# Retention on one Trainium2 core: the gate's product with the norm's weight and shift moves to GpSimd, and the output takes two passes instead of three

### Which function is being tuned?

```python
def _ret_output(o, gn_g, gn_b, gate, dtype):
    B, H, L, dv = o.shape
    mu = jnp.mean(o, axis=-1, keepdims=True)
    var = jnp.mean(jnp.square(o - mu), axis=-1, keepdims=True)
    on = (o - mu) * lax.rsqrt(var + EPS)
    on = jnp.transpose(on, (0, 2, 1, 3)).reshape(B, L, H * dv).astype(dtype)
    return (on * gn_g + gn_b) * jax.nn.silu(gate)
```

### What was edited?

GpSimd turns TG, for heads 0 to 2, into the whole factor of the output, and G into the whole addend: with `gn` halved once by ScalarE, TG becomes `(tanh + 1) * G * weight / 2` and G becomes `(tanh + 1) * G * shift / 2`. VectorE does the same for head 3 after that head's statistics. `gated` is then one product and one sum. The pass over TG that VectorE did in `statistics` is gone. G has two buffers, and the load of the next gate waits for other events.

```diff
-        G, TG = k.sb("G", [P, NT, RV]), k.sb("TG", [P, NT, RV])
+        G = [k.sb(f"G{b}", [P, NT, RV]) for b in range(2)]
+        TG = k.sb("TG", [P, NT, RV])
...
         @block.gpsimd
+            shape = [P, NT, RV]
             k.clear_spent(pool)
+            pool.wait_ge(S["gn_halved"], 1)
+            for h in range(HR - 1):
+                g = G[h % 2][:]
+                pool.wait_ge(S["gate_ready"], h + 1)
+                pool.tensor_tensor(TG[:], TG[:], g, ALU.mult).then_inc(S["gate_times"], 1)
+                pool.wait_ge(S["gate_times"], h + 1)
+                pool.tensor_tensor(TG[:], TG[:], g, ALU.add).then_inc(S["tg_ready"], 1)
+                pool.wait_ge(S["tg_ready"], h + 1)
+                pool.tensor_tensor(g, TG[:], bcast(gn[:, h, 1:2, :], shape), ALU.mult).then_inc(S["shift_gated"], 1)
+                pool.wait_ge(S["shift_gated"], h + 1)
+                pool.tensor_tensor(TG[:], TG[:], bcast(gn[:, h, 0:1, :], shape), ALU.mult).then_inc(S["tg_gained"], 1)
...
         @block.sync
                 if h + 1 < HR:
-                    sp.wait_ge(S["tg_ready"], h + 1)
+                    if h:
+                        sp.wait_ge(S["out_ready"], h)
                     load_gate(h + 1)
...
         @block.scalar
             def gate(h):
-                act.wait_ge(S["loaded_g"], 16 * (h + 1))
+                act.wait_ge(g_loaded[h % 2], 16 * (h // 2 + 1))
                 if h:
                     act.wait_ge(S["out_ready"], h)
-                act.activation(TG[:], G[:], ACT.Tanh, scale=0.5).then_inc(S["gate_ready"], 1)
+                act.activation(TG[:], G[h % 2][:], ACT.Tanh, scale=0.5).then_inc(S["gate_ready"], 1)
+                if h == 0:
+                    act.wait_ge(S["loaded_n"], 32)
+                    act.activation(gn[:], gn[:], ACT.Copy, scale=0.5).then_inc(S["gn_halved"], 1)
...
         @block.vector
             def statistics(h):
                 last.then_inc(S["stats_ready"], 1)
-                dve.wait_ge(S["gate_ready"], h + 1)
-                dve.scalar_tensor_tensor(TG[:], TG[:], 1.0, G[:], ALU.add, ALU.mult).then_inc(S["tg_ready"], 1)
                 dve.wait_ge(S["std_ready"], h + 1)
...
+            def last_gate():
+                h = HR - 1
+                g, shape = G[h % 2][:], [P, NT, RV]
+                dve.wait_ge(S["gate_ready"], h + 1)
+                do(dve.scalar_tensor_tensor(TG[:], TG[:], 1.0, g, ALU.add, ALU.mult))
+                do(dve.tensor_tensor(g, TG[:], bcast(gn[:, h, 1:2, :], shape), ALU.mult))
+                dve.tensor_tensor(TG[:], TG[:], bcast(gn[:, h, 0:1, :], shape), ALU.mult).then_inc(S["tg_gained"], 1)
+
             def gated(h):
                 o = O[h % 2][:]
-                if h == 0:
-                    dve.wait_ge(S["loaded_n"], 32)
                 dve.wait_ge(S["normed"], GRP * (h + 1))
-                dve.wait_ge(S["tg_ready"], h + 1)
-                do(dve.tensor_tensor(o, o, bcast(gn[:, h, 0:1, :], [P, NT, RV]), ALU.mult))
-                do(dve.tensor_tensor(o, o, bcast(gn[:, h, 1:2, :], [P, NT, RV]), ALU.add))
-                dve.scalar_tensor_tensor(o, o, 0.5, TG[:], ALU.mult, ALU.mult).then_inc(S["out_ready"], 1)
+                dve.wait_ge(S["tg_gained"], h + 1)
+                do(dve.tensor_tensor(o, o, TG[:], ALU.mult))
+                dve.tensor_tensor(o, o, G[h % 2][:], ALU.add).then_inc(S["out_ready"], 1)
...
+            last_gate()
             gated(HR - 1)
```

More of the change, by code:

```diff
@@ L2348, in retention @@
         pO = [k.ps(f"pO{b}") for b in range(GRP)]
-        names = """loaded_d loaded_n loaded_g loaded_b k_zeros neg_ready e_ready l_ready lg_ready exps_ready step cols_ready kz_ready u_ps u_moved
-            s_ps s_moved qx_ready states_ready o_ps normed stats_ready std_ready gate_ready tg_ready out_ready alone_ready row_ps
+        names = """loaded_d loaded_n loaded_b k_zeros neg_ready e_ready l_ready lg_ready exps_ready step cols_ready kz_ready u_ps u_moved
+            s_ps s_moved qx_ready states_ready o_ps normed stats_ready std_ready gate_ready gn_halved gate_times tg_ready shift_gated tg_gained out_ready alone_ready row_ps
             row_ready row_stored""".split()
         S = {n: k.sem(n) for n in names}
-        kv_loaded, qk_loaded, w_loaded, stored = ([k.sem(f"{n}{b}") for b in range(2)] for n in ("kv_loaded", "qk_loaded", "w_loaded", "stored"))
+        kv_loaded, qk_loaded, w_loaded, stored, g_loaded = ([k.sem(f"{n}{b}") for b in range(2)] for n in ("kv_loaded", "qk_loaded", "w_loaded", "stored", "g_loaded"))
         block = ctx.enter_context(nc.Block())
@@ L2380, in load_gate @@
             def load_gate(h):
-                sp.dma_start(G[:].rearrange("p n d -> p (n d)"), D["gr"][h * P:(h + 1) * P, 0:NT * RV]).then_inc(S["loaded_g"], 16)
+                sp.dma_start(G[h % 2][:].rearrange("p n d -> p (n d)"), D["gr"][h * P:(h + 1) * P, 0:NT * RV]).then_inc(g_loaded[h % 2], 16)
             def load_w(n):
```

### What did one profiled run look like?

The page is one execution under the profiler, slowest core; times in us unless marked ns, Lnnn a source line. Parts: engine busy times, 40 slices in busy tenths (PEclk is TensorE's granted clock), DMA queues, the critical chain, the costliest instruction groups (busy, mean ns, idle before and its releaser), DMA issues. The chain is left out here.

```text
span 4701.7 us, 62499 instructions
## 1 busy us (share of the span) xinstructions
PE 4155.1 (88%) x21994; PEld 3447.7 (73%) x21994; DVE 3094.2 (66%) x3968; ACT 2335.9 (50%) x3681; POOL 1238.6 (26%) x805
## 2 busy tenths in 40 slices
PE   7999879999886997999799999997698699999960
PEld 5777668998765886888678788785476588888850
DVE  6676555555476775444477776766655799999866
ACT  3434323333311554323288888883322477777743
POOL 0000032222110000000189999990000022222222
PEclk9999989999998998999899999998899799999985
DMA  5344331111277333222330000008533488888957
GB/s 181 132 150 136 132 116 56 55 55 55 90 219 207 130 100 125 70 67 72 97 138 14 21 14 14 17 9 280 193 129 117 192 335 317 342 328 342 399 217 299
DMA packets 357224, 701.06 MB, mean 149 GB/s; under 512 B 62928, under 2 KB 244304, under 8 KB 339152
## 3 DMA queue, kind: packets, MB, share of 16 engines
q1 hardware_dynamic: 327984, 618.04, 37.8%
q0 software_dynamic: 13824, 50.34, 2.8%
q10 hardware_dynamic: 15264, 30.81, 2.0%
HBM read 585.06 MB, written 194.51 MB: 166 GB/s over the span
## 5 line engine op out<-in xcount | busy, mean ns | idle before, releaser
L2145 POOL TENSOR_TENSOR a_PL<-a_PT,a_PH 128x512 fp32r<-128x512 f32 x576 | 764.9, 1350 | 81.0 <-ACT a_PH L2248 79.9
L3165 POOL DMA_INDIRECT e_XG<-between_h,all_slots x64 | 214.1, 3346 | 1179.9 <-PE e_pT L3173 642.8
L2278 DVE TENSOR_REDUCE a_part<-a_pA 128x1 f32<-128x1024 f32 (+1 forms) x384 | 366.9, 958 | 238.3 <-PE a_pA L2168 235.2
L2246 ACT ACTIVATE a_PT<-a_pB 128x512 f32<-128x512 f32 x576 | 341.1, 592 | 104.3 <-PE a_pB L2191 102.9
L2248 ACT ACTIVATE a_PH<-a_PT 128x512 fp32r<-128x512 f32 x576 | 364.2, 632 | 18.4
L1021 DVE TENSOR_REDUCE a_maxima<-a_pS 128x1 f32<-128x512 f32 x256 | 176.8, 691 | 169.1 <-PE a_pS L916 168.2
L857 POOL TENSOR_TENSOR a_QL<-a_RQ,a_QT 128x512 fp32r<-128x512 f32 x16 | 20.6, 1290 | 987.7 <-DVE a_QP L1056 958.2
L994 ACT ACTIVATE a_PT<-a_pT 128x512 f32<-128x512 f32 x128 | 69.5, 594 | 415.8 <-PE a_pT L934 415.8
L948 PE MATMUL a_pO<-a_V,a_PT 128*128 128x128 f32 x2048 | 249.4, 275 | 0.3 <-DVE a_PT L1034 0.3
L948 PEld LDWEIGHTS a_pO<-a_V,a_PT 128*128 128x128 f32 x2048 | 243.4, 192 | 5.9 <-DVE a_PT L1034 0.6
L2168 PE MATMUL a_pA<-a_KH,a_QA 128*128 128x512 f32 (+1 forms) x640 | 201.3, 382 | 44.3 <-DVE a_KH L2256 17.7
(11 more groups left out here) (552 smaller groups left out, 10707.7 us busy)
## 6 DMA issues: line engine op xcount, KB each, us to landing
w_gate<-in_moe_w_gate SPq DMA_DIRECT2D x49, 2048.0 KB, 7.6
w_up<-in_moe_w_up SPq DMA_DIRECT2D x48, 2048.0 KB, 11.8
w_down<-in_moe_w_down SPq DMA_DIRECT2D x47, 2048.0 KB
between_yb<-e_Y SPq DMA_DIRECT2D x47, 512.0 KB, 7.3
between_x<-m_X SPq DMA_DIRECT2D x32, 512.0 KB, 3.0
r_W<-in_w_ada SPq DMA_DIRECT2D x8, 2048.0 KB, 21.0
between_yb<-a_zeros SPq DMA_DIRECT2D x31, 512.0 KB, 12.9
between_tv<-p_OV SPq DMA_DIRECT2D x16, 576.0 KB, 2.8
```

Source lines behind the costliest of these rows:

```text
L2145: pool.tensor_tensor(PL[:, t % RING, :], PT[:, t % RING, :], PH[:, t % RING, :].bitcast(F32), ALU.subtract).then_inc(S["p_low"], 1)
L2246: act.activation(PT[:, t % RING, :], pB[t % 2][:], ACT.Exp, scale=scale).then_inc(S["p_ready"], 1)
L2278: dve.tensor_reduce(part[:, h, r % (NG2 // G4):r % (NG2 // G4) + 1], src, AX_X, ALU.max).then_inc(S["maxed"], 1)
```

### How fast was the old version?

| | |
|---|---|
| median of 3 runs | 4704.63 us (4699.98 to 4708.75) |
| the profiled execution | 4703.52 us, span 4701.7 us |
| retention stage | about 3187 to 3363 us of the span |
| in 3262.00 to 3296.00 us (34 us, one head) | PE 29.69 us busy, DVE 32.26, ACT 13.32, POOL 0.00 |
| in the same stretch | granted clock 1.00, DMA share 1.03, 334 GB/s |
| starts of `gated` for heads 0 to 3 | 3261.96, 3295.66, 3332.02 and 3352.78 us |

### Faster or slower?

The kernel now needs 0.6% more time.

The changed kernel took 4733.45 us (median, 4729.02 to 4736.93); beside it the kernel before took 4704.86 us. The ratio is 1.006, with a 95% interval of 1.0047 to 1.0073: slower by about 28 us. The profiled execution has a span of 4735.1 us.

A forecast was written before the change was run, and what follows sets the result against it. VectorE was taken to bound the retention stage, busy 32 of one head's 34 us. 4704.6 - 6.9 - 2.7 + 11.3 + 2.0 = 4708.3 us; predicted 4707 us, range 4696 to 4716 us, 0.70 chance within 0.2%.

The forecast's parts named there:

- its pass over TG (the tile of the gate's factor) lies beside the path: Retention stage: the square root comes at 3277.62 only because ScalarE first copies the products; dropping the pass gains nothing, heads 0-2.
- 6.9 + 2.7 us: Retention stage: 6.9 us gained from the dropped pass of `gated` in three heads, 2.7 us in the last head.
- the 2.29 us forecast: Heads 0 to 2: the dropped pass of `gated` is on the path and gains 2.29 us for each head.
- GpSimd's four passes in 16 to 20 us: GpSimd beside VectorE: four passes from the tanh's end at 3272.2 to about 3291, before `gated` wants it at 3295.66.
- The price of one, 3.62 us: GpSimd: a product of 2048 columns took 3.62 us, the basis for pricing the four passes.
- VectorE slowed by 0.96 ns a column where both operands are in SBUF: VectorE beside GpSimd: a per-column slowdown read from L2268, costing 11.3 us for states and queries in heads 2 and 3.
- Forecast for the states, queries and keys were 13.3 us: Heads 2 and 3: 11.3 us from states (3.7 us) and queries (2.0 us); head 1's keys: 2 us.
- The scaling of the queries priced at 2.0 us a head: VectorE in heads 2 and 3: scaling the queries beside GpSimd's passes loses 2.0 us in each.
- The scaling of the keys priced at 2 us: VectorE in head 1: the keys, beside GpSimd's work on the first gate, should lose 2 us.

### Why was the prediction wrong?

The prediction gave 4707 us, most likely within 0.2%; measured were 4733.45 us, slower by 28.6 us. The main cause is VectorE standing still while GpSimd's passes run. With GpSimd's passes cut to one sixteenth of their columns, and all else of the change kept, the stage was 32.3 us shorter (160.03 for 192.31 us). With four GpSimd products a head put beside the kernel before, and nothing else changed, the stage was 28.4 us longer than before and the kernel took 4738.42 us. The stage's balance, against the kernel before, is -6.6 us for the lighter work on VectorE, +29.9 us for the holding and +2.4 us for a later load of head 1's values, which no run explains: 25.7 us. The remaining 2 to 3 us between that and the medians lie outside the stage or within the interval of the ratio (22 to 34 us); no run places them.

- **VectorE bounds the stage, and its pass over TG (the tile of the gate's factor) lies beside the path, so that dropping it gives nothing in heads 0 to 2: right in part.** In head 0 VectorE waited 1.95 us for ScalarE's square root behind that pass. In head 2 of the kernel before the square root was done at 3311.68, and VectorE went on only at 3313.43, when the pass was over, so 1.75 us of it were on the path there, and 0.5 us in head 1. Lines of the kernel before, ScalarE then VectorE:

```profile
3311.37 0.31 ACT L2461 ACTIVATE r_sd<-r_aggr,all_eps 128x16 f32<-128x16 f32 x1
...
3311.25 2.26 DVE L2554 SCALAR_TENSOR_TENSOR r_TG<-r_TG,r_G 128x2048 f32<-128x2048 f32 x1
3313.43 0.24 DVE L2556 RECIPROCAL r_rs<-r_sd 128x16 f32<-128x16 f32 x1
```

- **The gain, forecast at 6.9 + 2.7 us: too large.** With GpSimd's passes cut to one sixteenth, so without the holding, the stage gained 6.6 us. From the `gated` (the output's product and sum) of head 2 to the end it gained 5.2 us, as forecast. From head 0 to head 1 it gained nothing, since the gate's load came 1.70 us after the tanh was ready for it and ScalarE's copies stand behind the tanh. From head 1 to head 2 it gained 2.05 us, near the 2.29 us forecast by luck: 2.31 us for the dropped pass, 1.66 us lost to a later square root, 1.40 us less waiting for TensorE's scores.
- **GpSimd's four passes in 16 to 20 us, done before `gated` wants them: right.** They took 18.4 us on head 1's gate (3288.80 to 3307.15), 4.5 to 4.8 us a pass mostly, with no VectorE wait for them. The price of one, 3.62 us from a product with both inputs broadcast, was too low. Why these are slower was not tried; the product of a tile of zeros with itself, without broadcast, took 3.60 us. The Trainium skill (GPSIMD Engine Reference, "Elementwise — side-by-side cycle accounting") has 4497 ns for such a sum, and this trace's sum took 4.50 to 4.51 us.
- **The failing step: "VectorE slowed by 0.96 ns a column where both operands are in SBUF".** It read one group elsewhere, a difference of two tiles over 1024 columns with 1.22 us at best and 2.21 us in the median, as a slower rate. The trace of the kernel before shows it as a wait. In 15 of its 16 cases that operation began inside a GpSimd instruction and ended about 1.09 us after it, and the next GpSimd instruction, 1.29 us as a rule, took 2.28 us and ended about 1.15 us after VectorE. The sixteenth, with 1.22 us, ran beside a GpSimd memset. One case of the 15, VectorE then the two GpSimd instructions:

```profile
2435.95 2.21 DVE L2268 TENSOR_TENSOR a_QA<-a_RQ,a_QA 64x1024 fp32r<-64x1024 f32 x1
...
2435.34 1.74 POOL L2145 TENSOR_TENSOR a_PL<-a_PT,a_PH 128x512 fp32r<-128x512 f32 x1
...
2437.04 2.28 POOL L2145 TENSOR_TENSOR a_PL<-a_PT,a_PH 128x512 fp32r<-128x512 f32 x1
```

A rate and a wait give the same 0.98 us there and part here, where GpSimd's instructions are 3.5 times as long. A wait doesn't depend on the columns of the operation that waits: a shift of 16 columns took 3.13 us, and states of 128 columns took 4.51 and 4.55 us in place of 0.35. Forecast for the states, queries and keys were 13.3 us; the held operations were 33.7 us longer together, of which 29.9 us reached the stage.

- **The scaling of the queries priced at 2.0 us a head: wrong in place as well.** It kept its 2293 ns, since all of GpSimd's passes were over by then.
- **The scaling of the keys priced at 2 us: too small by a factor of 5.** It lost 10.3 us, at three waits.

That it is a wait and not a rate was tested by cutting the passes into 16 pieces each: the longest state fell from 4.51 to 0.52 us and the kernel took 4712.02 us. That it goes by what GpSimd does, and not by how busy it is, was tested with memsets in place of the products: 18.6 us a head of GpSimd time left every state at 0.35 us, and the kernel took 4709.33 us.

The Trainium skill (SBUF — State Buffer, "Who interferes with whom") states this rule: VectorE's second pair of SBUF ports is also GpSimd's only pair, it is taken as an exclusive lock for a whole instruction, and a VectorE operation with two SBUF inputs contends only with a GpSimd instruction that reads SBUF, while `copy`, `cast` and `tensor_scalar` in their 2-port modes contend with any. The traces agree: states of 4.51 us beside reading products and 0.35 us beside memsets, keys held by both, and statistics, which read PSUM, at 3.25 to 3.26 us with and without GpSimd's products. Only beside short pieces do they differ from a lock over the whole recorded instruction: there a state lost 0.10 us next to instructions of 0.455 us. Applied ahead of the run, to four instructions of 4.5 us a head, the rule would have given, as an estimate, up to 18 us of standing still a head, less what other operations cover.

### What carries over to other kernels?

Before work goes to GpSimd, list what VectorE does at that time: operations with two SBUF inputs (and fast scalings) on VectorE's path can stand still for most of the time in which GpSimd reads, however small they are: for 12.2 of its 19.2 us in head 3 here. If the work must be there, put it beside VectorE operations that read PSUM, or one input at the plain rate, and consider shorter instructions. They made the stage 16.2 us shorter here, although GpSimd's own work grew by 10 to 12 us a head, and the kernel was still no faster than before the change (4712.02 us for 4704.59). Where the median of a form lies well above its shortest duration, look whether the long ones end after an instruction of the other engine, by no more than their own shortest duration: that speaks for a wait and not a rate.

### What did the runs show of the hardware?

- The holding works both ways. In head 3 of the changed kernel a two-input operation of VectorE (3332.36 to 3333.58) ran as GpSimd's first pass came up, and that pass has a length of 5.38 us in place of 4.52. Beside the keys of head 1 two passes took 4.83 and 4.82 us. In the kernel with products put beside the kernel before, a product took 5.53 us in place of 3.60 beside VectorE's pass over TG.
- Between two dependent GpSimd passes lies a gap of about 0.08 us. At one of them the waiting shift ended (3297.93) and one state ran as well (to 3298.18) before VectorE stood still again. Short pieces that follow one another without a gap cost a state only 0.10 us, though each piece takes 0.455 us; why it is so little was not tried.
- A fixed cost shows on GpSimd: 128 columns took 0.455 us and 2048 columns 4.5 us, and the 16 pieces of a pass took 6.65 us undisturbed (less than 16 times 0.455 us, as their records overlap a little).
- Products of 2048 columns on GpSimd differ in their time: 4.52 us for a product of two tiles, and 3.60 us for the product of a tile of zeros with itself. Why was not tried.
